# A hybrid attention and state-space block on eight cores: order of the value units, convolution buffers, reload of the scan's output, and where one product runs

**Profiler page.** One profiled execution on the slowest core, in us unless ns is written; L12 is line 12 of the kernel. 1 busy time (PEld: TensorE's weight loads), 2 busy tenths in 40 slices (PEclk: granted clock), 3 DMA queues, 4 the chain that ended last, 5 costly groups with the idle time before them and its releaser, 6 DMA issues.

```text
span 2643.6 us, 45982 instructions; the slowest of 8 cores (2621.0 to 2643.6 us)
## 1 busy us (share of the span) xinstructions
PE 2470.3 (93%) x16234; PEld 1453.6 (55%) x16234; DVE 1599.0 (60%) x2196; ACT 1287.9 (49%) x2539; POOL 331.3 (13%) x317
## 2 busy tenths in 40 slices
PE   5899989989999998999999999999999989999998
PEld 4576746747665554555555564646464634444443
DVE  4646686676576744458787878787878743111134
ACT  6624424424333464458676868686868644000012
POOL 0000000000000010011212121211111221233310
PEclk9899989999999999999999999999999999999999
DMA  9523523423433385253525344343444499577573
GB/s 250 132 51 65 77 57 76 81 57 69 78 68 67 61 104 92 56 84 73 96 69 85 88 80 93 73 100 73 92 80 90 71 202 144 131 140 143 112 188 130
DMA packets 207206, 256.40 MB, mean 97 GB/s; under 512 B 120708, under 2 KB 164996, under 8 KB 192520
## 3 DMA queue, kind: packets, MB, share of 16 engines
q0 software_dynamic: 131472, 130.30, 34.5%
q1 hardware_dynamic: 74792, 122.25, 14.8%
q10 hardware_dynamic: 720, 0.92, 0.2%
HBM read 348.33 MB, written 35.39 MB: 145 GB/s over the span
## 4 chain that ended last, share of the span: by engine, by line
PE 60%; DVE 15%; ACT 8%; issue 8%; DMA 7%; DVEq 1%; POOL 1%; SPq 0%; ACTq 0%; POOLq 0%
PE ps L706 23%; PE ps L747 11%; PE ps L761 9%; PE ps L875 7%; DVE arena L1479 4%; PE ps L998 3%; ACT arena L1216 2%; DMA xnT<-w_o 2%; PE ps L772 2%; DMA Gd<-arena 2%; DMA wbf<-wt 1%; ACT L1216 1%; DVE arena L1453 1%; PE ps L908 1%; DVE arena L1346 1%
## 5 line engine op out<-in xcount | busy, mean ns | idle before, releaser
L706 PE MATMUL ps<-xnT,wbf 128*128 128x512 bf16 x4352 | 969.2, 382 | 20.1 <-DMA wbf<-wt 16.5
L706 PEld LDWEIGHTS ps<-xnT,wbf 128*128 128x128 bf16 x4352 | 421.4, 98 | 523.4 <-issue 41.2
L747 PE MATMUL ps<-xnT,wbf 128*128 128x512 bf16 (+1 forms) x2048 | 446.5, 378 | 19.8 <-DVE arena L1339 19.8
L1479 DVE SCALAR_TENSOR_TENSOR arena<-arena,cst_s 128x1024 f32<-128x1024 f32 x264 | 345.3, 1308 | 39.6 <-ACT arena L1164 21.3
L747 PEld LDWEIGHTS ps<-xnT,wbf 128*128 128x128 bf16 x2048 | 195.1, 100 | 247.6 <-issue 40.6
L761 PE MATMUL ps<-wbf,xnT 128*128 128x256 bf16 x2368 | 265.0, 273 | 0.5 <-ACT arena L1062 0.4
L1604 POOL DMA_DIRECT2D wbf<-wt x145 | 111.8, 771 | 1194.4 <-PE ps L747 524.7
L761 PEld LDWEIGHTS ps<-wbf,xnT 128*128 128x128 bf16 x2368 | 250.5, 123 | 8.4 <-issue 0.8
L875 PE MATMUL ps<-wbf,xnT 128*128 128x256 bf16 x2048 | 228.8, 273 | 0.0
L875 PEld LDWEIGHTS ps<-wbf,xnT 128*128 128x128 bf16 x2048 | 199.2, 98 | 23.7 <-issue 0.2
L1362 DVE TENSOR_TENSOR arena<-ps,arena 128x512 f32<-128x512 f32 (+1 forms) x96 | 66.0, 687 | 231.6 <-PE ps L804 231.2
(11 more groups left out here) (167 smaller groups left out, 2981.5 us busy)
## 6 DMA issues: line engine op xcount, KB each, us to landing
wbf<-wt POOLq DMA_DIRECT2D x88, 1024.0 KB, 9.2
arena<-CSd SPq DMA_DIRECT2D x64, 512.0 KB, 3.9
wbf<-wt POOLq DMA_DIRECT2D x56, 512.0 KB, 7.5
arena<-x SPq DMA_DIRECT2D x24, 1024.0 KB, 12.3
Od<-arena SPq DMA_DIRECT2D x64, 128.0 KB, 2.5
arena<-Od SPq DMA_DIRECT2D x32, 256.0 KB, 3.1
Gd<-arena SPq DMA_DIRECT2D x32, 256.0 KB, 4.5
arena<-Gd SPq DMA_DIRECT2D x32, 256.0 KB, 7.8
```

Source lines behind the costliest of these rows:

```text
L706: ins = PE.matmul(out=bank(b0 + tt), lhsT=wb[:, kc, ct * 128:(ct + 1) * 128], rhs=rhs(koff + kc, tt), start=(first and kc == 0), stop=(las ...
L747: ins = PE.matmul(out=bank(b0 + j + n)[:, 0:t1 - t0], lhsT=wb[:, kc, ct * 128:(ct + 1) * 128], rhs=m.xnT[:, kc, t0:t1], start=(kc == 0), s ...
L1479: V.scalar_tensor_tensor(out=m.cacc[k % 2], in0=m.xraw[h][:, t:t + 1024], scalar=cst[:, C_CW + cti * 4 + t:C_CW + cti * 4 + t + 1], in1=m. ...
```

**Old kernel.**

| what | value |
|---|---|
| time, median of 3 runs | 2637.82 us (lowest 2637.73, highest 2799.68) |
| profiled execution: its time | 2644.67 us |
| profiled execution: span of the slowest core (core 3) | 2643.6 us |
| TensorE matmul (PE) busy | 2470.3 us, 93% |
| TensorE weight load (PEld) busy | 1453.6 us, 55% |
| VectorE (DVE) busy | 1599.0 us, 60% |
| ScalarE (ACT) busy | 1287.9 us, 49% |
| GpSimd (POOL) busy | 331.3 us, 13% |
| granted TensorE clock, core 3 | 0.984 |
| spans of the eight cores | 2621.0 to 2643.6 us |

**Reference program.**

```python
def reference(x, positions, ...):
    xn = rms_norm(h, norm_w[layer])
    proj = xn @ w_in[layer]
    q, k, v, z_attn, z_ssd, xbc, dt_raw, gate_logits = jnp.split(proj, split_idx, axis=-1)
    q = partial_rope(q.reshape(grp), positions)
    k = partial_rope(k.reshape(grp), positions)
    attn = dilated_mixture_attention(q, k, v.reshape(grp))      # three groups, dilation 1, 4, 16
    y_attn = (attn * jax.nn.silu(z_attn)) @ w_attn_br[layer]
    ssd = ssd_mixer(xbc, z_ssd, dt_raw, ...)
    y_ssd = ssd @ w_ssd_br[layer]
    gates = jax.nn.sigmoid(gate_logits + gate_b[layer])
    merged = gates[:, :, 0] * y_attn + gates[:, :, 1] * y_ssd
    h = h + merged @ w_out[layer]
    return rms_norm(h, final_norm_w)

def ssd_mixer(...):                                             # 8 groups, chunks of 128 tokens
    xbc = jax.nn.silu(causal_depthwise_conv(xbc, conv_w, conv_b))
    ...
    y = y_diag + y_off + xs * d_skip
    y = y * jax.nn.silu(z)
    return rms_norm(y, norm_w)
```

**Modification.** The value units of an attention step, which stood between its query and its key units, are put between and behind the key units. The convolution's input buffer is chosen by the running number of the convolution instead of by the half, and the first three columns of a first half are copied from a block of zeros. The first pair of attention gate units becomes eight units of one token block each, placed among the transposes of those blocks. The scan's output comes back over z units and every second gate unit instead of over successive gate units. The product of the scan's output with the gate path is issued on GpSimd instead of VectorE, and VectorE waits for it before it writes t1 again.

```diff
-    out = out[:2] + [("v", hb, g, tuple(blks[b4:b4 + 4])) for b4 in range(0, len(blks), 4)] + out[2:]
+    v = [("v", hb, g, tuple(blks[b4:b4 + 4])) for b4 in range(0, len(blks), 4)]
+    q, k = out[:2], out[2:]
+    out = q + v[:1] + k[:2] + v[1:2] + k[2:] + v[2:]
...
-    out = x("qrt", 0) + x("qrt", 1) + x("qe", 2)[:1] + x("e", 0) + x("rt", 2) + x("q", 3) + x("e", 1) + x("rt", 3) + x("e", 2) + x("e", 3)
+    zb = [("zb", 0, b // 4, b % 4) for b in range(8)]
+    out = x("qrt", 0) + x("qrt", 1) + x("q", 2) + x("e", 0) + x("rt", 2) + [zb[0]] + x("q", 3) + x("e", 1) + x("rt", 3) + [zb[1]] + x("e", 2) + [zb[2]] + x("e", 3) + [zb[3]]
     out += x("qr", 4) + [za[0]] + x("t", 4) + x("qr", 5) + x("q", 6) + x("e", 4) + x("r", 6) + x("qr", 7) + [za[2]]
-    out += x("t", 5) + x("t", 6) + x("e", 5) + x("t", 7) + x("e", 6) + x("e", 7)
+    out += x("t", 5) + [zb[4]] + x("e", 5) + x("t", 6) + [zb[5]] + x("e", 6) + x("t", 7) + [zb[6]] + x("e", 7) + [zb[7]]
...
+    def reload(q4):
+        SP.wait_ge(*ev.at("proj", "conv", 7, 3, 0))
+        SP.wait_ge(*ev.at("YGT", 3, 7))
+        SP.dma_start(out=m.xnT[:, q4 * 4:(q4 + 1) * 4, 0:NO], in_=m.YGT[q4 * 512:(q4 + 1) * 512, :].rearrange("(k p) t -> p k t", p=128),
+                     ).then_inc(*ev.sig("yt_landed", "YT", by=16))
...
-            if p in (17, 18, 19, 20):
+            if p in (16, 18):
+                reload((p - 16) // 2 + 2)
+            elif p in (20, 22, 24):
...
-            elif p in (21, 22, 23):
+        elif it in (("z", 7, 1, 0), ("z", 7, 0, 1)):
+            reload(it[3])
...
+        elif kind == "zb":
+            _, hb, q, ci = it
+            b0 = 2 * SLOT["za", hb, q]
+            PE.wait_ge(*ev.at("xnT", 4 * q + ci))
+            if ci == 0:
+                wb = tile(("za", hb))
+                wait_bank(b0, b0 + 1)
+            for kc in range(KC):
+                ins = PE.matmul(out=bank(b0 + ci // 2)[:, (ci % 2) * 256:(ci % 2 + 1) * 256], lhsT=m.xnT[:, kc, 1024 + (q * 4 + ci) * 128:1152 + (q * 4 + ci) * 128],
+                                rhs=wb[:, kc, 0:256], start=(kc == 0), stop=(kc == KC - 1))
...
-        elif kind == "za":
+        elif kind == "za" and it[1]:
...
-            xr, cti, b0 = m.xraw[h], conv_ch(g, i), 2 * SLOT[it]
-            old = [x for x in CONVS[:k] if x[3] == h]
-            if old:
-                A.wait_ge(*ev.at("taps", *old[-1][1:]))
-            else:
-                A.wait_ge(*ev.at("zeroed"))
+            xr, cti, b0 = m.xraw[k % 2], conv_ch(g, i), 2 * SLOT[it]
+            if k >= 2:
+                A.wait_ge(*ev.at("taps", *CONVS[k - 2][1:]))
...
-                A.activation(out=xr[:, 0:3], in_=m.xraw[0][:, 1024:1027], func=AF.Copy).then_inc(*ev.sig("halo_moved", "halo moved", g, i))
+                A.activation(out=xr[:, 0:3], in_=m.xraw[(k - 1) % 2][:, 1024:1027], func=AF.Copy).then_inc(*ev.sig("halo_moved", "halo moved", g, i))
             else:
...
+                A.activation(out=xr[:, 0:3], in_=m.zeros[:, 0:3], func=AF.Copy)
...
             V.wait_ge(*ev.at("yo", g, c))
+            if q:
+                V.wait_ge(*ev.at("ygb", *before(g, c)))
...
-            V.tensor_tensor(out=m.ygb[q % 2], in0=m.t1, in1=m.z_tm[:, c, :], op=ALU.mult).then_inc(*ev.sig("y_gated", "ygb", g, c))
...
+        if it[0] == "f2":
+            _, g, c = it
+            q = g * 8 + c
+            P.wait_ge(*ev.at("skip added", g, c))
+            if c % 4 == 0:
+                P.wait_ge(*ev.at("z", g, 1, c // 4))
+            if q >= 2:
+                P.wait_ge(*ev.at("ygT mm", *before(g, c, 2)))
+                P.wait_ge(*ev.at("yg squared", *before(g, c, 2)))
+            P.tensor_tensor(out=m.ygb[q % 2], in0=m.t1, in1=m.z_tm[:, c, :], op=ALU.mult).then_inc(*ev.sig("y_gated", "ygb", g, c))
```

More of the change, by code:

```diff
@@ L174, in __init__ @@
         self.xraw = [carve(90624 + i * 4112, [128, 1028], F32) for i in range(2)]
+        self.zeros = carve(90112, [128, 4], F32)
         self.cacc = [carve(98848 + i * 4096, [128, NO], F32) for i in range(2)]
@@ L295, in first_step @@
     za = [("za", hb, q) for hb in range(2) for q in range(2)]
-    q, k, v = qk[:2], qk[-4:], qk[2:-4]
+    q, k, v = qk[:2], [u for u in qk if u[1] == "k"], [u for u in qk if u[0] == "v"]
     klo = [("qk", "k", 0, 2, ((0, lo, lo + 512), (1, lo, lo + 512))) for lo in (0, 512)]
-    out = x("qrt", 0) + x("qrt", 1) + x("qe", 2)[:1] + x("e", 0) + x("rt", 2) + x("q", 3) + x("e", 1) + x("rt", 3) + x("e", 2) + x("e", 3)
+    zb = [("zb", 0, b // 4, b % 4) for b in range(8)]
+    out = x("qrt", 0) + x("qrt", 1) + x("q", 2) + x("e", 0) + x("rt", 2) + [zb[0]] + x("q", 3) + x("e", 1) + x("rt", 3) + [zb[1]] + x("e", 2) + [zb[2]] + x("e", 3) + [zb[3]]
     out += x("qr", 4) + [za[0]] + x("t", 4) + x("qr", 5) + x("q", 6) + x("e", 4) + x("r", 6) + x("qr", 7) + [za[2]]
-    out += x("t", 5) + x("t", 6) + x("e", 5) + x("t", 7) + x("e", 6) + x("e", 7)
+    out += x("t", 5) + [zb[4]] + x("e", 5) + x("t", 6) + [zb[5]] + x("e", 6) + x("t", 7) + [zb[6]] + x("e", 7) + [zb[7]]
     prev, there = [], []
@@ L356, in attn_plan @@
     return out
-X_NEEDED = {("za", 0, 0): 3, ("za", 0, 1): 7, ("qk", "k", 0, 2, ((0, 0, 512), (1, 0, 512))): 11, ("qk", "k", 0, 2, ((0, 512, 1024), (1, 512, 1024))): 15}
+X_NEEDED = {("qk", "k", 0, 2, ((0, 0, 512), (1, 0, 512))): 11, ("qk", "k", 0, 2, ((0, 512, 1024), (1, 512, 1024))): 15}
 def v_runs(sub):
@@ L630, in sp_program @@
             SP.dma_start(out=m.Gd[p * 128:(p + 1) * 128, :], in_=m.gst).then_inc(*ev.sig("gate_stored", "Gd", p, by=16))
-            if p in (17, 18, 19, 20):
-                q4 = p - 17
+            if p in (16, 18):
+                reload((p - 16) // 2 + 2)
+            elif p in (20, 22, 24):
+                q4 = (p - 20) // 2
                 if q4 == 0:
-                    SP.wait_ge(*ev.at("halo mm", 7))
                     SP.wait_ge(*ev.at("YGT", 6, 7))
-                SP.dma_start(out=m.xnT[:, q4 * 4:(q4 + 1) * 4, 0:NO], in_=m.YGT[q4 * 512:(q4 + 1) * 512, :].rearrange("(k p) t -> p k t", p=128),
-                             ).then_inc(*ev.sig("yt_landed", "YT", by=16))
-            elif p in (21, 22, 23):
-                q4 = p - 21
-                if q4 == 0:
                     SP.wait_ge(*ev.at("taps", 7, 3, 1))
@@ L763, in pe_program @@
             free[b0] = free[b0 + 1] = it
-        elif kind == "za":
+        elif kind == "zb":
[8 more added lines that the diff above has]
+                                rhs=wb[:, kc, 0:256], start=(kc == 0), stop=(kc == KC - 1))
+            if ci == 3:
+                ins.then_inc(*ev.sig("projected", "proj", "za", hb, q))
+                free[b0] = free[b0 + 1] = ("za", hb, q)
+        elif kind == "za" and it[1]:
             _, hb, q = it
@@ L1141, in act_program @@
             k = CONVS.index(it)
-            xr, cti, b0 = m.xraw[h], conv_ch(g, i), 2 * SLOT[it]
-            old = [x for x in CONVS[:k] if x[3] == h]
-            if old:
-                A.wait_ge(*ev.at("taps", *old[-1][1:]))
-            else:
-                A.wait_ge(*ev.at("zeroed"))
+            xr, cti, b0 = m.xraw[k % 2], conv_ch(g, i), 2 * SLOT[it]
+            if k >= 2:
+                A.wait_ge(*ev.at("taps", *CONVS[k - 2][1:]))
+            if k and CONVS[k - 1][3] and CONVS[k - 1][2] < 5:
+                A.wait_ge(*ev.at("halo moved", *CONVS[k - 1][1:3]))
             if i != 5:
@@ L1155, in act_program @@
                 A.wait_ge(*ev.at("xr", g, i, 0))
-                A.activation(out=xr[:, 0:3], in_=m.xraw[0][:, 1024:1027], func=AF.Copy).then_inc(*ev.sig("halo_moved", "halo moved", g, i))
+                A.activation(out=xr[:, 0:3], in_=m.xraw[(k - 1) % 2][:, 1024:1027], func=AF.Copy).then_inc(*ev.sig("halo_moved", "halo moved", g, i))
             else:
-                halo = [x for x in CONVS[:k] if x[2] < 5 and x[3] == 1]
-                if halo:
-                    A.wait_ge(*ev.at("halo moved", *halo[-1][1:3]))
+                if k == 0:
+                    A.wait_ge(*ev.at("zeroed"))
+                A.activation(out=xr[:, 0:3], in_=m.zeros[:, 0:3], func=AF.Copy)
             A.activation(out=xr[:, 3:1027], in_=bank(b0, 2), func=AF.Copy).then_inc(*ev.sig("xbc_copied", "xr", g, i, h))
@@ L1427, in dve_program @@
     V.wait_ge(*ev.at("ATd", 3))
-    V.memset(m.xraw[0][:, 0:3], 0.0).then_inc(*ev.sig("halo_zeroed", "zeroed"))
+    V.memset(m.zeros, 0.0).then_inc(*ev.sig("halo_zeroed", "zeroed"))
     V.memset(m.sq, 0.0)
@@ L1478, in dve_program @@
                 V.wait_ge(*(ev.at("conv copied", g, i, h) if t == 0 else ev.at("tap", g, i, h, t - 1)))
-                V.scalar_tensor_tensor(out=m.cacc[k % 2], in0=m.xraw[h][:, t:t + 1024], scalar=cst[:, C_CW + cti * 4 + t:C_CW + cti * 4 + t + 1],
+                V.scalar_tensor_tensor(out=m.cacc[k % 2], in0=m.xraw[k % 2][:, t:t + 1024], scalar=cst[:, C_CW + cti * 4 + t:C_CW + cti * 4 + t + 1],
```

(4 more changed lines are left out.)

**After the run.** New time over old: 0.9959, so close to no change.

| what | before | after |
|---|---|---|
| time, median of 11 runs | 2641.77 us | 2628.18 us |
| ratio to before, 95% interval | | 0.9959 (0.9944 to 0.9973) |
| profiled execution: its time, span of its slowest core | 2644.67 us, 2643.6 us (core 3) | 2626.37 us, 2625.3 us (core 0) |
| PE busy | 2470.3 us | 2450.3 us |
| VectorE busy | 1599.0 us | 1557.0 us |

The change is 0.4% faster, about 11 us (2641.77 x 0.0041); 58 us were forecast. The ratio is taken over undisturbed runs only, so it is not the quotient of the medians. PE busy cannot be compared as it stands: on core 0 after the change 225 of 16234 matmul records are missing; on cores with all records it is 2453 to 2474 us before and 2453 to 2466 us after.

What follows compares the result with a forecast made beforehand. TensorE, busy for 93% of the span, was taken to set the time, so only its waits could be won. The terms 11 + 13 + 8 + 11 + 10 + 5 = 58 us off 2637.8 gave about 2580 us, range 2553 to 2612.

Steps and rivals of the forecast that it cites:

- Values between and behind the keys: Attention steps: the projections' wait for the rotated bank (19.8 us) loses about 11, the scores' wait (16.4 us) about 13.
- Alternating convolution buffers: Scan's convolution: removing the ScalarE copy that holds the chunk product's bank saves 11 of 13.8 us.
- The thinner reload: Reload of the scan's output: spread over more gate units, weights arrive earlier, saving 10 of 16.5 us.
- The product on GpSimd: Scan's gate-path product: 0.7 us a chunk of net relief, 42 us of VectorE over 64 chunks, only 5 on TensorE.
- The gate done by block: First tokens' transposes: gate work fills some of their 20.5 us wait for VectorE; loading sets the pace, so 8 us.
- the strongest rival: Scan and attention: slowed VectorE operations, delayed state cast and weights, late value and key tiles; about 2660 us; over 2% slower: 0.03.

**Why the forecast missed: the value units moved their waits and made new ones.**

The forecast was 2580 us, a gain of 58; the measured gain is 0.4% (0.9944 to 0.9973), about 11 us. The main cause lies in the attention stage: 24 us were to be won there, and it became 15.6 us longer (912.6 to 928.2 us), which gave back half of a gain of 31 us in the scan. The loss is made by one thing: in the four attention steps of dilation 1 the value unit of a single block was put behind the last key unit. And the 24 us did not come in the other eight steps either, where the waits only moved: the stage takes 910.1 us with the new order kept in them and 910.6 us with the old order everywhere.

- *Values between and behind the keys would take about 24 us of waits from attention.* This step failed. The forecast took 11 us from the projections' wait of 19.8 us for a bank whose rotation is not done, and 13 us from the scores' wait of 16.4 us for the last rotation, as if each could be shortened for itself. The scores' wait did vanish, but VectorE's work in a crowded slot (a projection unit with the attention parts issued behind it), 11.4 us against TensorE's 7.7, stayed, and the projections' wait doubled to 39.3 us. What the forecast overlooked altogether is that a unit hides the softmax issued before it and the rotation of the key before it only if it is long. Behind the 1.9 us unit TensorE waits 1.5 us for the softmax and 1.2 to 1.3 us for the PSUM bank of the key that VectorE is still rotating; the short key unit, now apart from it, brings a softmax wait of 1.35 us or more of its own (before, the two units shared one of 1.39 us); and in half of the steps the next unit runs at the slower clock (8.6 to 8.8 instead of about 7.1 us). With values first again in these steps alone, they went from 225.8 back to 210.0 us (210.1 before the change), attention from 928.2 to 910.1 us, and the kernel to 0.9856 (0.9803 to 0.9908) of the time before. With the short unit moved between the keys the steps also took 210.2 us, though the steps of dilation 16 then took 7 us more.
- *Alternating convolution buffers would save 11 of 13.8 us.* Right in mechanism, too small: with the buffers by half again TensorE waited 15.3 us for the copied columns and the scan took 20 us longer. The units behind these waits often run at a lower clock, 1.68 us each, but most of that is taken from the next wait; what makes up the rest of the 20 us is not shown.
- *The thinner reload would save 10 us.* Right in direction: with the loads put together again the waits for weights at the scan's end were 8.7 to 15.4 us instead of 3.8 to 7.1, and the scan took 8 us longer on two cores. The size is not certain, since in another run, with the spread reload, two cores were 7 us longer in the scan too (1177.5 against 1170.5 us).
- *The product on GpSimd would relieve VectorE by 42 us and TensorE by 5.* VectorE's busy time fell by 42.0 us, as forecast from the operation's slowness beside GpSimd. TensorE gained nothing in the scan: with the product back on VectorE the scan took 1170.9 us against 1170.5.
- *The gate done by block would save 8 us.* The first stage is 4.3 us shorter; this part was not run alone. The transposes' wait for VectorE stayed (22.6 us, 20.5 before): it was not filled.
- *Late value and key tiles and slower VectorE operations*, the strongest rival: the tiles did not come late, as no wait for weights stands in the attention stage. VectorE's two operations did slow down, by 475 and 365 ns, at no cost to TensorE's time in the scan.

The scan's 31 us are thus 20 for the buffers, about 8 for the reload and 0 for the product, each undone by itself; the other 3 us are not assigned. Open as well is why the branch projections are 2.6 us longer: four of the eight cores take 283 to 284 instead of 278 us there, and on these four the first of them waits 3.0 to 4.3 us for the last gate's output. With the product back on VectorE one core of eight took 284 us and the others 278 to 279, which points at the product's place but does not prove it.

The Trainium skill, page TensorE: Matmul & The Clock Gate, section "HAM oscillation — how this bites in real kernels", describes waits between stretches of matmuls after which each next stretch starts at the lower clock. The trace agrees in part: with the buffers by half a unit took 8.75 instead of 7.07 us behind a wait of 2.4 us, but before the change, on core 7, a unit behind the same wait of 2.4 us took 7.07 us.

**What to carry to other kernels.**

A wait that one engine causes by having more work than a slot holds does not go away when units are reordered: count the work per slot in the new order (here 11.4 against 7.7 us), or expect to find the wait under another line. Before a unit is moved to hide something, compare its length in every variant of the loop; the one short unit in four steps cost more than the order gained in the other eight. A unit behind a wait on TensorE may run slower as well; whether that costs time depends on the wait that comes next, so put the part back alone and measure the stage. Relief on another engine, even where TensorE waits for it, need not shorten the stage.

**What was not expected of the hardware.**

That VectorE would be slowed beside GpSimd's two products was forecast; how much it can be in a single chunk was not. After the change (core 3), the same operation alone and then beside GpSimd's two products, VectorE first, then GpSimd:

```profile
1424.60 1.23 DVE L1526 TENSOR_TENSOR arena<-arena 128x1024 bf16<-128x1024 f32 x1 [6.19 <-ACT arena L1236]
...
1429.93 1.81 DVE L1526 TENSOR_TENSOR arena<-arena 128x1024 bf16<-128x1024 f32 x1 [0.56 <-ACT arena L1236]
1431.66 1.52 DVE L1533 TENSOR_TENSOR arena<-arena 128x512 bf16<-128x512 bf16 x1
```

```profile
1429.51 1.15 POOL L1648 TENSOR_TENSOR arena<-arena 128x512 bf16<-128x512 f32 x1 [8.67 <-DVE arena L1547]
1430.63 2.01 POOL L1658 TENSOR_TENSOR arena<-arena,cst_s 128x512 f32<-128x512 bf16 x1
```

L1526 takes 1.81 instead of 1.23 us and L1533 1.52 instead of 0.68 us, and GpSimd's skip product, 1050 ns on average before the change, takes 2.01 us here. The Trainium skill, page SBUF — State Buffer, section "🔬 SBUF: two separate sides", says that a VectorE operation with two inputs in SBUF and a GpSimd operation that reads SBUF exclude each other. The trace agrees in direction: both sides grow longer.
